# Seven reordered places, and an MLP whose up product runs ahead of the inverse root of its LayerNorm

## The diff under test

Seven places of the program order change: the low halves of the attention's output are taken inside the last convolution; the low halves of some weight tiles (layer 0 down tiles, the tiles of the odd input projection) come earlier or later among the evictions; the down product waits for each of its weight tiles in turn; one weight load goes ahead of a table load. The second MLP takes as input the centred values times the gain, without the inverse root, and the shift of LayerNorm as one column more (two with padding, NTB = NT1 + 2) in each half. The sums leave PSUM, are multiplied by the inverse root (and 1.0 for the shift's column) on VectorE, and ScalarE adds the shift's column as the bias of a relu, squares and rounds. The first two up units are computed chunk by chunk together, and the variance after them; the squares are added on VectorE, so that one matmul makes the variance in place of eight. The scaled residual is made in block 2, and its transposes go to block 3 of TensorE in place of block 1.

```diff
@@ -73,6 +73,7 @@
 NTAIL = NT1 - P
+NTB = NT1 + 2
 HW, LOW = 192, 256
...
@@ -149,10 +150,18 @@
 
-def later_tiles(b):
+def later_tiles(b, rounded=False):
 
     up = list(range(up_tile(b + 1), up_tile(b + 1) + 4)) if b < N_HB - 1 else []
     both = up + list(range(down_tile(b), down_tile(b) + 4))
+    if rounded:
+        return [both[2:4], both[4:6], both[6:7], both[7:8]] if b == 0 else [both[2 * j:2 * j + 2] for j in range(4)] if b < N_HB - 1 \
+            else [both[j:j + 1] for j in range(4)]
+    if b == 0:
+        return [both[0:2], both[2:3], both[3:5], both[5:6]]
+    if b == 1:
+        both = list(range(down_tile(0) + 2, down_tile(0) + 4)) + both
+        return [both[0:3], both[3:5], both[5:8], both[8:]]
     return [both[j * len(both) // 4:(j + 1) * len(both) // 4] for j in range(4)]
...
@@ -1041,7 +1053,7 @@
             act.activation(CSO[:, :, :], US[:, :, NS:], ACT.Copy).then_inc(states_out, 1)
-            for t in range(T_OIN + 12, T_OIN + 16):
+            for t in range(T_OIN + 12, T_OIN + 14):
                 w_high(t)
...
@@ -1052,8 +1064,8 @@
                         v1_taken(j, g)
-                if i == 3:
-                    w_high(T_GW)
+                for t in {1: (T_OIN + 14,), 2: (T_OIN + 15,), 3: (T_GW,)}.get(i, ()):
+                    w_high(t)
                 for n in TURNS_AT[i]:
...
@@ -1077,17 +1089,25 @@
                 act.activation(YQS[:, k:k + 2, 0:NT1], YQ[:, k:k + 2, :], ACT.Copy).then_inc(yq_hi, 1)
-            for t in range(T_O1 + 5, T_M1 + 8):
+            c0 = C_B + 8 * norm_of(4)
+            act.activation(XQB[:, :, NT1:NT1 + 1], COLS[:, c0:c0 + KC].rearrange("p (k a) -> p k a", a=1), ACT.Copy)\
+               .then_inc(bias_hi, 1)
+            for t in range(T_O1 + 5, T_M1 + 5):
                 w_high(t)
-            ln_squares(4)
-            w_high(T_M1 + 8)
+
+            def square(k):
+                act.activation(LSQ[1][:, k, :], ZQ[:, k, :], ACT.Square).then_inc(ln_sq, 1)
+
+            for k in range(KC):
+                act.wait_ge(ln_cent, 8 * 4 + k + 1)
+                act.activation(XQB[:, k, 0:NT1], ZQ[:, k, :], ACT.Copy, scale=col(C_G + 8 * norm_of(4) + k)).then_inc(ln_hi, 1)
+                if k:
+                    square(k - 1)
+            square(KC - 1)
+            w_high(T_M1 + 5)
             ln_root(4)
-            for t in range(T_M1 + 9, T_M1 + 11):
-                w_high(t)
-            ln_affine(4, range(KC))
-            w_high(T_M1 + 11)
             for b_ in range(N_HB):
-                lows = later_tiles(b_)
+                highs = later_tiles(b_, True)
                 for j in range(4):
...
@@ -1095,20 +1115,25 @@
 
-                    act.activation(HB[:, n % 2, :], unit_bank(key)[:, NT1:2 * NT1], ACT.Copy).then_inc(b_copy, 1)
-
-                    if b_ == 0:
-                        ln_residual(4, (2 * j, 2 * j + 1))
-                    else:
-                        for t in lows[j][0:1]:
+                    act.activation(HB[:, n % 2, :], unit_bank(key)[:, NTB:2 * NTB], ACT.Copy).then_inc(b_copy, 1)
+
+                    if b_:
+                        for t in highs[j][0:1]:
                             w_high(t)
-                    act.wait_ge(hr_ready, n + 1)
+                    act.wait_ge(hs_ready, n + 1)
+                    if n >= 2:
+                        act.wait_ge(hidq_lo, n - 1)
+                    link(act.activation(HR[:, n % 2, :], HS[:, n % 2, 0:NT1], ACT.Relu, bias=HS[:, n % 2, NT1:NT1 + 1]))
+                    link(act.activation(HR[:, n % 2, :], HR[:, n % 2, :], ACT.Square))
                     if b_ >= 2:
                         act.wait_ge(down_mm, 4 * (b_ - 2) + j + 1)
                     act.activation(HIDQ[:, b_ % 2, j, 0:NT1], HR[:, n % 2, :], ACT.Copy).then_inc(hidq_hi, 1)
-                    if b_:
-                        for t in lows[j][1:]:
-                            w_high(t)
+                    for t in highs[j][1:] if b_ else highs[j]:
+                        w_high(t)
+                    if b_ == 2:
+                        for k in (2 * j, 2 * j + 1):
+                            act.wait_ge(ln_norm, 8 * 4 + k + 1)
+                            ln_residual(4, (k,))
 
...
@@ -1215,7 +1240,7 @@
 
-            def convolve(j):
+            def convolve(j, between=None):
 
...
@@ -1233,6 +1258,8 @@
                     dve.tensor_scalar(C01[:, k, 0:1], CB[:, C_S + P * k + P - 1:C_S + P * k + P], MK[:, 5:6], None, ALU.mult)
+                if between is not None:
+                    between()
                 dve.tensor_scalar(CV[:, 0:NS], CSB[:, j, 0:NS], tap(0), None, ALU.mult)
...
@@ -1262,11 +1289,15 @@
 
+            def y_low_attention():
+                y_low(0)
+                y_low(1)
+
             for i in range(24):
                 j, kind, g = i // 6, i % 6 // 2, i % 2
                 if i == 23:
-                    for n in range(4):
-                        y_low(n)
+                    y_low(2)
+                    y_low(3)
                 if 1 <= i <= N_JA:
...
@@ -1397,9 +1428,9 @@
                 ln_root(n, lambda: hidden_low(b_, g, (2,)))
-                hidden_low(b_, g, (3,))
                 for t in lows[1]:
                     w_low(t)
+                hidden_low(b_, g, (3,))
                 for i, chunks in enumerate(((0, 1), (2,), (3, 4), (5,), (6,), (7,))):
...
@@ -1428,8 +1459,10 @@
                 add_chunk(("o0",), 1, 1, 3 + i)
-                w_low(T_M0 + i)
+                if i < 3:
+                    w_low(T_M0 + i)
             add_chunk(("o0",), 1, 1, 7)
+            w_low(T_M0 + 3)
             w_low(T_M0 + 4)
...
@@ -1460,9 +1493,11 @@
                     hidden_and_norm(b_, 1, 2, lambda m: add_chunk(last, 1, 3, m),
-                                    ((), (), (), (T_OIN,), (T_OIN + 1,), (T_OIN + 2,), (), (T_OIN + 3,)))
+                                    ((), (), (), (T_OIN,), (T_OIN + 1,), (), (), ()))
                     for m in range(6, 8):
                         add_chunk(last, 1, 3, m)
+                    for t in (T_OIN + 2, T_OIN + 3):
+                        w_low(t)
                 else:
...
@@ -1599,7 +1634,9 @@
                                          op0=ALU.mult, op1=ALU.add).then_inc(taken_v, 1)
-                w_low(T_OIN + 12 + j)
+                if j == 1:
+                    w_low(T_OIN + 12)
+            w_low(T_OIN + 13)
 
...
@@ -1624,7 +1661,7 @@
                     pooled(2 + i)
-                for t in {4: (T_GW,), 9: (T_O1,), 10: (T_O1 + 1,), 12: (T_O1 + 2,), 13: (T_O1 + 3,), 14: (T_O1 + 4,)}.get(i, ()):
+                for t in {1: (T_OIN + 14,), 3: (T_OIN + 15,), 4: (T_GW,), 9: (T_O1,), 10: (T_O1 + 1,), 12: (T_O1 + 2,), 13: (T_O1 + 3,), 14: (T_O1 + 4,)}.get(i, ()):
                     w_low(t)
...
@@ -1654,6 +1691,12 @@
                 dve.memset(HIDQ[:, :, :, o:o + HW - NT1].rearrange("p a b f -> p (a b) f").bitcast(F32), 0.0).then_inc(pad_zero, 1)
+            dve.wait_ge(bias_hi, 1)
+            shift = C_B + 8 * norm_of(4)
+            dve.memset(XQB[:, :, NT1 + 1:NTB].bitcast(F32), 0.0)
+            dve.memset(XQB[:, :, NTB + NT1 + 1:2 * NTB].bitcast(F32), 0.0)
+            dve.tensor_tensor(XQB[:, :, NTB + NT1:NTB + NT1 + 1], COLS[:, shift:shift + KC].rearrange("p (k a) -> p k a", a=1),
+                              XQB[:, :, NT1:NT1 + 1].bitcast(F32), ALU.subtract).then_inc(bias_lo, 1)
             lows = {0: T_O1 + 5, 2: T_O1 + 6, 4: T_O1 + 7, 5: T_M1, 6: T_M1 + 1}
...
@@ -1661,11 +1704,38 @@
                     w_low(lows[m])
-            ln_center(4)
+            gain = C_G + 8 * norm_of(4)
+
+            def low_unscaled(k):
+                dve.wait_ge(ln_hi, 8 * 4 + k + 1)
+                dve.scalar_tensor_tensor(out=XQB[:, k, NTB:NTB + NT1], in0=ZQ[:, k, :], scalar=col(gain + k),
+                                         in1=XQB[:, k, 0:NT1].bitcast(F32), op0=ALU.mult, op1=ALU.subtract).then_inc(ln_lo, 1)
+
+            def add_square(k):
+                q = LSM[1][:, 1, :]
+                dve.wait_ge(ln_sq, 8 * 4 + k + 1)
+                if k == 1:
+                    ins = dve.tensor_tensor(q, LSQ[1][:, 0, :], LSQ[1][:, 1, :], ALU.add)
+                else:
+                    dve.wait_ge(ln_acc, 7 * 4 + k - 1)
+                    ins = dve.tensor_tensor(q, q, LSQ[1][:, k, :], ALU.add)
+                ins.then_inc(ln_acc, 1)
+
+            dve.wait_ge(stored_u, 16 * 2)
+            dve.memset(LRS[1][:, NT1:NTB], 1.0)
+            dve.wait_ge(ln_mean, 5)
+            for k in range(KC + 1):
+                if k < KC:
+                    dve.tensor_tensor(ZQ[:, k, :], ZQ[:, k, :], PS[:, 4, 0:NT1], ALU.subtract).then_inc(ln_cent, 1)
+                if k >= 1:
+                    low_unscaled(k - 1)
+                if k >= 4:
+                    add_square(k - 3)
+            add_square(KC - 2)
             w_low(T_M1 + 2)
+            add_square(KC - 1)
             w_low(T_M1 + 3)
             ln_root(4)
```

(86 more changed lines are left out.)

## The program it belongs to

```python
def layer_norm(x, g, b):
    mu = mean(x); var = mean((x - mu)**2)
    return (x - mu) * rsqrt(var + 1e-5) * g + b

def squared_relu_mlp(x, w1, w2):                 # w1 1024x4096, w2 4096x1024
    return jnp.square(jax.nn.relu(x @ w1)) @ w2

def trunk(x, ...):                               # 1024 prompt tokens, 8x8 sample tokens
    for layer in range(2):
        # layer 0: window attention (8 heads) beside a gated short convolution
        # layer 1: multi-scale pooling beside dilated window attention (8 heads)
        mix, st = even_mixer(x, ...) if layer % 2 == 0 else odd_mixer(x, ...)
        x = layer_norm(ALPHA * x + mix, ln1_g[layer], ln1_b[layer])
        x = layer_norm(ALPHA * x + squared_relu_mlp(x, w1[layer], w2[layer]), ln2_g[layer], ln2_b[layer])
    return x, states
```

## Where the time went without the edit

| | before |
|---|---|
| time, median of 3 runs | 1085.46 us (1085.34 to 1086.42) |
| profiled execution: its own time, span of the slowest core | 1083.81 us, 1082.0 us |
| spans of the 8 cores | 1072.7 to 1082.0 us |
| TensorE matmul busy | 1033.0 us, 95% |
| TensorE weight load busy | 982.3 us, 91% |
| VectorE busy | 575.6 us, 53% |
| ScalarE busy | 445.4 us, 41% |
| share of TensorE in the chain that ended last | 89% |
| mean granted TensorE clock of the core shown | 0.983 |

### Its profile

The page is one execution under the profiler, slowest core; times in us unless marked ns, Lnnn a source line. Parts: engine busy times, 40 slices in busy tenths (PEclk is TensorE's granted clock), DMA queues, the critical chain, the costliest instruction groups (busy, mean ns, idle before and its releaser), DMA issues.

```text
span 1082.0 us, 17121 instructions; the slowest of 8 cores (1072.7 to 1082.0 us)
## 1 busy us (share of the span) xinstructions
PE 1033.0 (95%) x6867; PEld 982.3 (91%) x6867; DVE 575.6 (53%) x1211; ACT 445.4 (41%) x825; POOL 0.2 (0%) x4
## 2 busy tenths in 40 slices
PE   5999999989989999999999999999998988999996
PEld 5998889989989999999999999998997877889895
DVE  4436556364953343434343333357945557866764
ACT  4414543332653514242323324226433466645551
POOL 0000000000000000000000000000000000000000
PEclk9999999989989999999999999999998999899998
DMA  8603122233312332323242323023225847676730
GB/s 229 224 1 123 40 68 84 78 78 118 118 40 91 105 117 79 117 79 117 61 119 65 124 61 98 20 79 99 77 74 180 268 142 250 228 240 222 263 116 26
DMA packets 39426, 127.59 MB, mean 118 GB/s; under 512 B 6564, under 2 KB 10548, under 8 KB 38580
## 3 DMA queue, kind: packets, MB, share of 16 engines
q1 hardware_dynamic: 38772, 118.02, 34.2%
q10 hardware_dynamic: 576, 8.48, 2.3%
HBM read 122.93 MB, written 12.03 MB: 125 GB/s over the span
## 4 chain that ended last, share of the span: by engine, by line
PE 89%; DVE 4%; DMA 3%; ACT 1%; issue 1%; SPq 1%; DVEq 0%; ACTq 0%
PE PS L1769 62%; PE PS L1785 8%; PE PS L1803 5%; PE PS L2208 4%; PE PS L2202 3%; DMA WR<-in_w 2%; DMA Z<-in_x 1%; PE PS L1853 1%; PE PS L1931 1%; PE PS L2157 1%; PE PS L1906 1%; PE PS L2125 1%; PE PS L1880 0%; PE PS L1937 0%; DVE WSA L1136 0%
## 5 line engine op out<-in xcount | busy, mean ns | idle before, releaser
L1769 PE MATMUL PS<-XS,WSB 128*128 128x324 f32 x1824 | 278.5, 314 | 4.3 <-DVE Y L1285 3.4
L1769 PEld LDWEIGHTS PS<-XS,WSB 128*128 128x128 f32 x1824 | 274.6, 190 | 5.8 <-issue 4.8
L1769 PE MATMUL PS<-XS,WSA 128*128 128x324 f32 (+4 forms) x1392 | 243.6, 334 | 17.4 <-DVE XS L1155 11.3
L1769 PEld LDWEIGHTS PS<-XS,WSA 128*128 128x128 f32 x1392 | 226.4, 191 | 28.3 <-issue 14.8
L1769 PE MATMUL PS<-HID,WSA 128*128 128x324 f32 x1152 | 173.2, 310 | 1.7 <-DVE Z L1307 1.7
L1769 PEld LDWEIGHTS PS<-HID,WSA 128*128 128x128 f32 x1152 | 170.5, 188 | 2.4 <-DVE Z L1307 2.4
L1307 DVE TENSOR_TENSOR Z<-Z,PS 128x324 f32<-128x324 f32 x144 | 70.0, 491 | 122.2 <-PE PS L1769 97.2
L717 ACT ACTIVATE WSA<-WR 128x1024 fp32r<-128x1024 f32 x94 | 97.5, 1048 | 85.9 <-PE PS L1769 46.9
L1136 DVE TENSOR_TENSOR WSA<-WR,WSA 128x1024 fp32r<-128x1024 f32 x95 | 115.7, 1221 | 30.0 <-ACT WSA L717 29.9
L902 ACT ACTIVATE RT<-PS 128x324 f32<-128x324 f32 x64 | 28.1, 440 | 223.9 <-PE PS L1769 223.9
L1390 DVE TENSOR_TENSOR HID<-ST,HID 128x324 fp32r<-128x324 f32 x64 | 31.8, 496 | 143.5 <-ACT HID L911 143.5
(11 more groups left out here) (283 smaller groups left out, 1012.7 us busy)
## 6 DMA issues: line engine op xcount, KB each, us to landing
WR<-in_w SPq DMA_DIRECT2D x179, 512.0 KB, 4.6
out_d_ks<-in_cache_d_k ACTq DMA_DIRECT2D x8, 510.0 KB, 4.2
out_d_vs<-in_cache_d_v ACTq DMA_DIRECT2D x8, 510.0 KB, 4.9
TH<-in_th SPq DMA_DIRECT2D x10, 320.0 KB, 3.1
TBD<-in_tbd SPq DMA_DIRECT2D x3, 1024.0 KB, 8.3
TBS<-in_tbs SPq DMA_DIRECT2D x8, 320.0 KB, 3.2
KCD<-in_kc SPq DMA_DIRECT2D x4, 640.0 KB, 6.6
VCD<-in_vc SPq DMA_DIRECT2D x5, 512.0 KB, 6.6
```

Source lines behind the costliest of these rows:

```text
L1769: last = pe.matmul(unit_bank(key)[:, 0:w], ws(t)[:, a, o:o + P], src[:, b_, k, c0:c0 + w], start=(k == 0 and n == 0), stop=(k == nk - 1 an ...
```

## On the chip

The kernel now needs 1.2% less time.

| | before | after |
|---|---|---|
| time, median | 1085.4 us | 1071.63 us |
| ratio, with its 95% interval | | 0.9875 (0.9858 to 0.9892) |
| slowest core, median core (spans) | 1082.0, 1079.3 us | 1068.4, 1065.2 us |
| mean granted clock, median core | 0.9855 | 0.991 |
| TensorE matmul busy | 1033.0 us | 1031.4 us |

TensorE does the same work. It stands still less, and it is slowed less.

What follows compares the result with a forecast made beforehand. TensorE, busy 95% of the span, bounds the kernel, so its stops set the time: 1085.5 - 8 (seven places) - 1 (second MLP) = about 1077.0 us, range 1071.5 to 1082.5.

Steps and rivals of the forecast that it cites:

- 9 us for the places: Seven reordered places: shortened TensorE stops give back about 2, 2.5, 3.5 and perhaps 1 us, together about 9, 8 counted.
- forecast 2.5: Stop of 3.54 us ahead of the first down product: starting on its first weight tile gives back about 2.5 us.
- forecast 3.5: Stop of 5.34 us ahead of the first v1 product: two late tiles moved in the q1 evictions, about 3.5 us back.
- a forecast 2: Stop of 3.35 us ahead of the output projection: attention low halves ready before the last gate, about 2 us back.
- forecast 1 for small ones: Small waits elsewhere than the three named stops: perhaps 1 us back.
- 1 us of gain for the new MLP: Second MLP: 1 us of gain counted, 0 to 6 possible, the two extra columns costing under 1 us.
- the head start is given back at the banks: Second MLP's first units: 7 us ahead, nearly all lost as units 4 to 7 wait for PSUM banks; unit 7 ends near 943.5.
- this catching up: Second MLP after the first units: ScalarE catches up during the down products; no size given.
- the forecast place: Second MLP: first two up units end near 921.5 us, where before they would end near 928.6.
- The strongest way to the other side: Second MLP: ScalarE falls behind in each of eight blocks, 1.5 us each, 12 in all, time 1088; slower given 0.05.

## Looking back

### Why the forecast had the right side and too small a gain

**The main cause.** The seven reordered places carry the whole gain: with them alone the kernel took 1067.65 us against 1084.92 (ratio 0.9867, 0.983 to 0.9904), with the new MLP alone 1088.48 (1.0039, 1.0024 to 1.0054). Two of them do most of it: the order of the low halves of the weight tiles ahead of the first down product of layer 0 (7.1 us when it was taken back alone), and that ahead of the first product of v1 in layer 1 (7.3). Each shortens a stop of TensorE, and with the stop goes a stretch in which the granted clock is half and the matmuls behind the stop are slower. The new MLP costs about 3 us, as the place where it puts the scaled residual makes TensorE stop for 3.15 us.

The forecast was 1077.0 us in 1071.5 to 1082.5; the median was 1071.63, and two of the four executions, 1070.09 and 1070.16 us, lie below the range. That the time came so near is luck in part: the gain of the places was put 8.5 us too low and that of the MLP about 4 us too high, and the two errors partly cancel.

**Step that failed: 9 us for the places, counted as standing time alone, of which 8 were taken.** The stage medians show 16.5 us before the mean of LayerNorm 4. The standing time was right as a sum, the clock was put at nothing.

- The standing time. Ahead of the first down product all 3.54 us went (forecast 2.5). Ahead of the first product of v1 4.4 us went on the slowest core and 3.7 in the median of the cores (forecast 3.5). Ahead of the output projection it was less, 0.8 for a forecast 2: the releaser VectorE went, and a wait of 2.52 us that the profile puts down to issue remained. A wait of 1.0 us near 285 us went too (forecast 1 for small ones). Together 9.1 us in the median: the sum of the forecast, though two of its terms were off by 1 us in opposite directions.
- The half clock behind the stops was not counted. Of the two groups of 24 matmuls that follow the two stops, that of the down product took 3.78 to 6.56 us by core before (median 5.75) and 4.0 after, that of v1 5.33 to 6.54 (median 5.95) and 3.8 after: 3.9 us together. With the 9.1 that is 13.0 of the 16.5 us; the rest is not put down to a place. The mean granted clock of the median core rose from 0.9855 to 0.991, which over 1070 us is 5.9 us of full clock, an upper bound for what the clock gives, since a part of it falls in stops.

Both places were taken out again from the kernel with all seven. Without the order ahead of the down product it took 7.1 us more: a stop of 3.54, the wait of 1.0, and 24 matmuls in 6.27 us in place of 3.83. Without the one ahead of v1 it took 7.3 us more: on core 0 a stop longer by 4.3 and matmuls slower by 1.9, on other cores stops of up to 7.00 us. The other places were not measured alone; with all seven the gain is 17.3 us, so they share about 3. The Trainium skill, page "TensorE: Matmul & The Clock Gate", section "Terms", puts the cost of a stretch at the lower ratio at its length times the share withheld. By that rule the 6.6 us at half around the down stop cost 3.3; the matmuls show 2.4, as 1.0 us of the stretch lies in the stop (granted clock 0.86 over its 3.54 us).

**Step that failed: 1 us of gain for the new MLP.** It costs about 3. The forecast had it that the head start is given back at the banks and that ScalarE catches up during the down products afterwards; this catching up is the step that failed. What it said of the beginning held. The first product starts 1.96 us after the mean started, where it had been 9.5. Two units are done near the forecast place, the results cannot leave PSUM before the root, and four of the units 3 to 7 wait for banks, 2.7 us in all on core 1. Of the head start of 7 us 2.2 are left at the first down product (28.5 for 30.7 us). The two extra columns cost nothing that the rows show: four units took 8.71 us with 336 columns and with 340.

What it left out is the residual of the LayerNorm, which the change moves from block 0, where ScalarE had idle time, to block 2, where ScalarE and VectorE hand each unit to and fro. There a unit takes ScalarE 5.53 us against 4.4 of TensorE, so that it falls 1.1 us behind in each. By the rows it is less the work than the order of the hand-over: in 1.60 of the 5.53 us ScalarE waits for VectorE's part of the residual. No run changed that order alone. One block later TensorE stops for 3.15 us, and the clock is half for a while behind that (0.93 over 25 us; it is 1.00 with the residual spread out). With the residual one chunk at a time over blocks 3 to 6, the same stage from the mean to the end fell from 172.7 to 168.65 us and two executions took 1066.64 and 1066.30 us; a wait of at most 0.66 us is left in block 7. That is also below the 169.85 us of the old MLP with the same places, so the product ahead of the root is worth about 1.2 us here, and the place of its residual cost about 4.

**The strongest way to the other side.** The forecast feared that ScalarE falls behind in every block, for 12 us. It fell behind clearly in one kind of block only, that with two chunks of the residual in each unit. In a block without the residual a unit takes it 4.05 us, less than TensorE's 4.4. The slower relu (0.44 us against 0.34 for the square and the copy, medians of 32) is not enough to tip it. For that difference the Trainium skill, page "ScalarE: Activation LUTs", section "What ACT_TABLE_LOAD costs", has a figure: a column operand as bias adds about 93 ns, and the trace agrees (0.44 less 0.34, though relu and square are different functions).

**Still open.** Made alone, the reordering ahead of v1 gave only 3.1 us (1081.81 against 1084.92), though it is worth 7.3 beside the others. Its trace shows that the low clock near 820 us went and that on six of the eight cores another came near 880 us (0.83 over 20 us on core 0), behind stops of 0.95 and 0.99 us. The same stops stand in the kernel with the seven places alone, where the clock stays at 1.00 on all eight cores, and in the changed kernel, where it falls on two (0.85 over 23 us on core 1). Why they tip the clock on one core and not on another is not settled. So a part of what a place gives depends on what the clock does elsewhere. That the new MLP costs about 3 us beside the places rests on the traces (172.7 against 169.85 us); the ratios of the kernel with and without it, 0.9875 and 0.9867, overlap, but the fastest execution with it took 1070.09 us, and seven of the ten without it less (1065.73 to 1069.37).

### What to carry to other kernels

Where one engine is busy 95% of the span, a stop of a few microseconds can cost more than its length, as both stops that were put back here show. Take its price from the idle time and from how much longer the same matmuls behind it take than elsewhere; the mean clock of the whole stretch overstates it, as a part lies in the stop. When a change moves work off an engine's critical place, follow that work to where it goes, and compare the time a unit takes there, waits between the engines included, with the pace of TensorE. And judge a place beside the others: alone, a removed stop can give less than it does in company.

### What the runs showed of the hardware that was not expected

- Around a stop of 3.54 us the clock was at half for about 6.6 us (core 0 before, and core 5 with the order ahead of the down product put back), around one of 7.12 us for 10. Of these 1.0 to 1.4 and 5.3 us lay in the stop; the 24 matmuls behind it took 2.2 to 2.4 us longer in both cases. So the short stop cost 1.6 to 1.7 times its length, the long one 1.3 times.
- Half clock came even behind two stops of 0.95 and 0.99 us with little work between (0.83 over 20 us on core 0 with the reordering ahead of v1 alone), and not always: on six of eight cores there, on none with the seven places alone.
- Part of the 17 us by which the seven places shorten the time is the slowest core: the spans of the eight cores lie in 1072.7 to 1082.0 us before and in 1060.9 to 1066.1 with the places alone. The stop ahead of v1 differed by 4 us between the cores before (3.10 to 7.12) and is 0.94 or 0.95 us since.
